# Decode attention in a hybrid decoder layer: one packed score tile for all heads, a lag of two sequences, values weighed inside the slab

### What is the reference?

```python
h = h + 0.5 * swiglu(rms_norm(h), w_ffn1...)                    # width 5632
u = rms_norm(h) @ w_in           # q, k, v (8 heads x 128) and 2 x 1024 columns for the convolution
# heads A: differential attention, 2 maps of 64 per head, ALiBi bias
#   w = softmax(s[map 0]) - lam * softmax(s[map 1]);  o = w @ v;  per-head RMS norm
# heads B: a * sigmoid(g) -> causal depthwise convolution of 31 taps -> group norm -> silu
h = h + concat(A, B) @ w_out
h = h + 0.5 * swiglu(rms_norm(h), w_ffn2...)
h = h + (p @ w_ple_proj) * sigmoid(rms_norm(h) @ w_ple_gate)
y = rms_norm(h)
```

### What was edited?

- Two heads share 32 partitions of a score tile, 16 each, so that one tile of 128 x 512 holds all eight heads. The stationary operand of a head is a window of 32 columns of the query tile, with zeros in the other head's 16; the even and the odd head of a pair accumulate into the same bank. Bias and maximum, exponential, transposes and copies run once per quarter where they ran twice, and values are weighed by four matmuls of 256 columns where there were eight of 128.
- The score tiles of two sequences are kept, so that values are weighed two sequences behind the scores where it was one. The window has 40 quarters where it had 36.
- The slabs are dealt out anew: one k slab in each of the first eight quarters; the v slabs in quarters 8 to 13, beside convolution slabs that begin at quarter 8; the last convolution slab falls in quarter 30.
- Within a quarter TensorE scores, transposes, takes the first half of the quarter's first slab, weighs the values, and takes the second half. In the ring a quarter has its keys first, then a slab, then its values, then a second slab if there is one.
- A v slab accumulates in the bank that also takes its transposes. GpSimd takes 27 (for the last convolution tile 16) of the 31 taps of the decoded tokens, VectorE the rest. The last convolution tile's norm moves from the output projection into the last sequence.

The core of the diff (renamed semaphores, tables and the ScalarE and VectorE orders are left out):

```diff
-POOL_TAPS = 23
+LAG = 2
+FIRST_CONV = GROUPS * LAG
+QUARTERS = GROUPS * (NB + LAG)
+POOL_TAPS = (27,) * 7 + (16,)
...
+def conv_step(t):
+
+    return divmod(t - FIRST_CONV, PERIOD)
+
+
+V_AT = {8: (0,), 9: (1,), 10: (2, 3), 11: (4,), 12: (5,), 13: (6, 7)}
+
+
+def slabs_at(t):
+
+    if t < 8:
+        return (t,)
+    c, r = conv_step(t)
+    conv = (16 + 2 * c + r,) if c < 8 and r < 2 else ()
+    return conv + tuple(8 + j for j in V_AT.get(t, ()))
+
+
+PROC = [k for t in range(QUARTERS) for k in slabs_at(t)]
...
+def splits_at(t):
+
+    if t < 7:
+        return slabs_at(t + 1)
+    if t == 7:
+        return slabs_at(8)[:1]
+    if t in V_AT:
+        return slabs_at(t)[1:] + slabs_at(t + 1)[:1]
+    c, r = conv_step(t)
+    if r == 0 and c < 8:
+        return (17 + 2 * c,)
+    return (18 + 2 * c,) if r == 2 and c < 7 else ()
...
+        coming = splits_at(t)
+        order += [("S", k) for k in coming[:1]]
+        if t == QUARTERS - 2:
+            order.append(("O", 0))
+        if b >= 0:
+            order += [("V", KV_SLOTS * b + 2 * q + e) for e in range(2)]
+        order += [("S", k) for k in coming[1:]]
     return order
...
-        S = place("S", [P, 2, KCOLS], offset=h_at)
+        S = [place(f"S{i}", [P, KCOLS], offset=h_at + 4 * KCOLS * i) for i in range(2)]
...
-        K_BANK, T_BANK = bank[0:2], bank[2:4]
-        O_BANK, D_BANK, G_BANK, H_BANK = bank[4], bank[5], bank[6], bank[7]
+        K_BANK, T_BANK, E_BANK = bank[0], bank[2], bank[3]
+        O_BANK = (bank[4], bank[1])
+        D_BANK, G_BANK, H_BANK = bank[5], bank[6], bank[7]
...
+        def window(b, head):
+            flat = Qb[b % QBUF][:, :, :].rearrange("p h n -> p (h n)")
+            at = 64 * (head // 2) + 16 * (head % 2)
+            return flat[:, at:at + 32]
...
-                    for half in range(2):
-                        nc.scalar.activation(S[:, half, cols], S[:, half, cols], ACT.Exp,
-                                             bias=e_bias[b % 2][:, half, g:g + 1],
-                                             accum_out=l_part[b % 2][:, half, g:g + 1]).then_inc(exped, 1)
+                    nc.scalar.activation(S[b % 2][:, cols], S[b % 2][:, cols], ACT.Exp,
+                                         bias=e_bias[b % 2][:, g:g + 1],
+                                         accum_out=l_part[b % 2][:, g:g + 1]).then_inc(exped, 1)
...
-                for half in range(2):
-                    vt.tensor_tensor_reduce(out=S[:, half, 512 * q:512 * q + 512], in0=K_BANK[half][:, :],
-                                            in1=bias_tab[:, half, :], scale=1.0, scalar=-3.0e38, op0=ALU.add,
-                                            op1=ALU.max, accum_out=g_max[:, half, q:q + 1]).then_inc(s_read, 1)
+                if b >= 2:
+                    dve.wait_ge(turned, PARTS * (b - 2) + TURN_AT[q] + 1)
+                vt.tensor_tensor_reduce(out=S[b % 2][:, 512 * q:512 * q + 512], in0=K_BANK[:, :],
+                                        in1=bias_tab[:, :], scale=1.0, scalar=-3.0e38, op0=ALU.add,
+                                        op1=ALU.max, accum_out=g_max[b % 2][:, q:q + 1]).then_inc(s_read, 1)
...
+            def sample_rest(c):
+
+                for n, k in enumerate(range(POOL_TAPS[c], TAPS)):
+                    rows = u_s[:, c, :, k:k + TS]
+                    if n == 0:
+                        vt.tensor_scalar(y_rest[:, :, :], rows, wdw[:, c, k:k + 1], None, ALU.mult
+                                         ).then_inc(s_rest, 1)
+                    else:
+                        dve.wait_ge(s_rest, RESTED[c] + n)
+                        vt.scalar_tensor_tensor(out=y_rest[:, :, :], in0=rows, scalar=wdw[:, c, k:k + 1],
+                                                in1=y_rest[:, :, :], op0=ALU.mult, op1=ALU.add).then_inc(s_rest, 1)
+
+            def sample_added(c):
+
+                dve.wait_ge(s_tapped, TAPPED[c + 1])
+                dve.wait_ge(s_rest, RESTED[c + 1] - 1)
+                ys = y_c[:, SEQ:NTOK].rearrange("p (s t) -> p s t", t=TS)
+                vt.tensor_tensor(ys, ys, y_rest[:, :, :], ALU.add).then_inc(s_rest, 1)
...
+            def v_half(j, e):
+                if e == 0 and j:
+                    pe.wait_ge(vtok_done, j)
+                half_of(2 * PROC_AT[8 + j] + e, E_BANK[:, 0:NTOK])
...
-                    for half in range(2):
+                    for odd_head in range(2):
                         for j in range(4):
-                            e = mm(K_BANK[half][32 * j:32 * j + 32, 256 * e2:256 * e2 + 256],
-                                   Qb[b % 2][:, 4 * half + j, :], keys[:, :, 4 * half + j, :], start=True, stop=True)
+                            head = 2 * j + odd_head
+                            e = mm(K_BANK[32 * j:32 * j + 32, 256 * e2:256 * e2 + 256], window(b, head),
+                                   keys[:, :, head, :], start=odd_head == 0, stop=odd_head == 1)
                     e.then_inc(k_used, 1)
...
+                n = PARTS * b + TURN_AT[g]
+                pe.wait_ge(exped, n + 1)
+                if n:
+                    pe.wait_ge(et_done, n)
+                if g == "new":
+                    e = nc.tensor.transpose(T_BANK[:, 0:P], S[b % 2][:, KCOLS - P:KCOLS], ident[:, :])
+                else:
+                    for i in range(4):
+                        at = 512 * g + P * i
+                        e = nc.tensor.transpose(T_BANK[:, P * i:P * i + P], S[b % 2][:, at:at + P], ident[:, :])
+                e.then_inc(turned, 1)
...
-                        for half in range(2):
-                            for j in range(4):
-                                e = mm(o_part(b, half, j), et_of(b, g)[:, half, 2 * e2 + i, 32 * j:32 * j + 32],
-                                       values[:, i, 4 * half + j, :], start=first and half == 0, stop=last,
-                                       skip_group_check=True)
+                        for j in range(4):
+                            e = mm(O_BANK[b % 2][32 * j:32 * j + 32, 0:2 * P], ET[g % 2][:, 2 * e2 + i, 32 * j:32 * j + 32],
+                                   values[:, i, 2 * j:2 * j + 2, :], start=first, stop=last, skip_group_check=True)
...
+            for t in range(FIRST_CONV):
+                if t == 7:
+                    k_slab(t)
+                score(*divmod(t, GROUPS))
+                if t < 7:
+                    k_slab(t)
             score_new(0)
+            score_new(1)
+            for t in range(FIRST_CONV, QUARTERS - GROUPS):
+                it, q = divmod(t, GROUPS)
+                b = it - LAG
+                c, r = conv_step(t)
+                hd = c - 1
+                slabs = slabs_at(t)
+                if it < NB:
+                    score(it, q)
+                if q == 0 and b >= 2:
+                    combine(b - 1)
+                turn(b, q)
+                if t - 1 in V_AT:
+                    v_turn(V_AT[t - 1][-1])
+                if r == 2 and 0 <= hd < HEADS:
+                    head_values(hd)
+                if slabs:
+                    any_half(slabs[0], 0)
+                if r == 0 and 0 <= hd < HEADS:
+                    head_scores(hd)
+                if r == 2 and 0 <= c - 1 < 7:
+                    conv_mean(c - 1)
+                weigh(b, q)
+                if slabs:
+                    any_half(slabs[0], 1)
+                if q == GROUPS - 1 and it < NB:
+                    score_new(it)
+                if r == 2 and 0 <= hd < HEADS:
+                    head_sum(hd)
+                if r == 1 and 0 <= hd < HEADS:
+                    head_turn(hd)
                 if q == 1:
+                    turn(b, "new")
+                if t == FIRST_CONV + 6:
+                    weigh_new(0)
+                if q == 2 and b:
+                    weigh_new(b)
+                if len(V_AT.get(t, ())) == 2:
+                    v_turn(V_AT[t][0])
+                if r == 2 and 0 <= c - 1 < 7:
+                    conv_var(c - 1)
+                if t == FIRST_CONV + 7:
+                    combine(0)
+                if len(slabs) == 2:
+                    for e in range(2):
+                        any_half(slabs[1], e)
...
             b = NB - 1
             combine(b - 1)
             turn(b, 0)
+            conv_mean(7)
             turn(b, 1)
             weigh(b, 0)
             turn(b, "new")
+            conv_var(7)
             turn(b, 2)
             weigh(b, 1)
             weigh_new(b)
```

More of the change, by code:

```diff
@@ L68 @@
 PERIOD = 3
-POOL_TAPS = 23
+LAG = 2
+FIRST_CONV = GROUPS * LAG
+QUARTERS = GROUPS * (NB + LAG)
+POOL_TAPS = (27,) * 7 + (16,)
+TAPPED = [sum(POOL_TAPS[:c]) for c in range(9)]
+RESTED = [sum(TAPS - n + 1 for n in POOL_TAPS[:c]) for c in range(9)]
 S_FFN1 = 0
@@ L100, in ring_order @@
+PROC = [k for t in range(QUARTERS) for k in slabs_at(t)]
+PROC_AT = {k: p for p, k in enumerate(PROC)}
+assert sorted(PROC) == list(range(N_WIN))
+def splits_at(t):
[9 more added lines that the diff above has]
```

(220 more changed lines are left out.)

644 lines of the change are left out of this document (182 added, 462 removed).

### What did one profiled run look like?

The page is one execution under the profiler, slowest core; times in us unless marked ns, Lnnn a source line. Parts: engine busy times, 40 slices in busy tenths (PEclk is TensorE's granted clock), DMA queues, the critical chain, the costliest instruction groups (busy, mean ns, idle before and its releaser), DMA issues. The chain is left out here.

```text
span 2696.4 us, 49978 instructions
## 1 busy us (share of the span) xinstructions
PE 2612.3 (97%) x20082; PEld 2544.1 (94%) x20082; DVE 1493.6 (55%) x2093; ACT 949.0 (35%) x1097; POOL 346.6 (13%) x610
## 2 busy tenths in 40 slices
PE   8999999999999999998888899999999999999998
PEld 7999999999999999977777799999999999999997
DVE  5555555555555654357786645555555555555654
ACT  5222322223222332345456443222222222222443
POOL 3000000000000120046786110000000000000222
PEclk9999999999999999999998999999999999999999
DMA  6444444444444457899999644444444444344342
GB/s 236 152 155 144 153 147 149 149 147 155 142 153 144 151 184 272 321 366 366 367 387 346 256 155 150 148 152 144 156 143 153 146 150 156 141 155 141 139 157 86
DMA packets 93556, 506.42 MB, mean 188 GB/s; under 512 B 10562, under 2 KB 10563, under 8 KB 53891
## 3 DMA queue, kind: packets, MB, share of 16 engines
q1 hardware_dynamic: 92306, 496.59, 50.8%
q0 software_dynamic: 1136, 8.32, 0.9%
HBM read 495.63 MB, written 9.23 MB: 187 GB/s over the span
## 5 line engine op out<-in xcount | busy, mean ns | idle before, releaser
L1668 PE MATMUL bank<-x_hi,w_hi 128*128 128x320 f32 x3456 | 1072.9, 310 | 21.6 <-DVE x_lo L1095 10.4
L1669 PE MATMUL bank<-x_lo,w_hi 128*128 128x320 f32 x3456 | 1070.1, 310 | 0.0
L1670 PE MATMUL bank<-x_hi,w_lo 128*128 128x320 f32 x3456 | 1070.0, 310 | 0.0
L1078 DVE TENSOR_TENSOR w_lo<-raw,w_hi 128x2048 fp32r<-128x2048 f32 x301 | 689.2, 2290 | 300.1 <-ACT w_hi L650 280.9
L650 ACT CAST w_hi<-raw 128x2048 fp32r<-128x2048 f32 x286 | 544.4, 1903 | 796.8 <-PE bank L1670 794.9
L1668 PEld LDWEIGHTS bank<-x_hi,w_hi 128*128 128x128 f32 x3456 | 650.5, 188 | 25.2 <-issue 14.1
L1669 PEld LDWEIGHTS bank<-x_lo,w_hi 128*128 128x128 f32 x3456 | 650.6, 188 | 0.4
L1670 PEld LDWEIGHTS bank<-x_hi,w_lo 128*128 128x128 f32 x3456 | 650.6, 188 | 0.0
L1668 PE MATMUL bank<-mid_hi,w_hi 128*128 128x320 f32 x1408 | 435.3, 309 | 1.0 <-DVE w_lo L1078 1.0
L1669 PE MATMUL bank<-mid_lo,w_hi 128*128 128x320 f32 x1408 | 435.1, 309 | 0.0
L1670 PE MATMUL bank<-mid_hi,w_lo 128*128 128x320 f32 x1408 | 435.1, 309 | 0.0
(11 more groups left out here) (218 smaller groups left out, 2031.6 us busy)
## 6 DMA issues: line engine op xcount, KB each, us to landing
raw<-slabs_ffn SPq DMA_DIRECT2D x263, 1024.0 KB, 4.7
raw<-k_pool SPq DMA_DIRECT2D x128, 512.0 KB, 6.5
raw<-v_pool SPq DMA_DIRECT2D x128, 512.0 KB, 6.1
raw<-slabs_in SPq DMA_DIRECT2D x64, 512.0 KB, 7.5
raw<-slabs_ple SPq DMA_DIRECT2D x18, 1024.0 KB, 4.7
raw<-slabs_out SPq DMA_DIRECT2D x16, 1024.0 KB, 6.5
raw<-slabs_in SPq DMA_DIRECT2D x8, 1024.0 KB, 4.8
h<-x_t SPq DMA_DIRECT2D x4, 640.0 KB, 9.6
```

What stands on the lines that cost most here:

```text
L1078: vt.tensor_tensor(w_lo[n % 2][:, :, :], raw[n % 4][:, :].rearrange("p (k n) -> p k n", n=P), w_hi[n % 2][:, :, :].bitcast(F32), ALU.subtr ...
L1668: mm(out, w_hi[w2][:, t, :], xh, start=start, stop=False)
L1669: mm(out, w_hi[w2][:, t, :], xl, start=False, stop=False)
L1670: return mm(out, w_lo[w2][:, t, :], xh, start=False, stop=stop)
```

### How fast was the old version?

| | |
|---|---|
| median of 3 runs | 2702.09 us (2699.84 to 2706.2) |
| profiled execution, its span | 2696.4 us |
| PE busy | 2612.3 us (97%) |
| DVE busy | 1493.6 us (55%) |
| ACT busy | 949.0 us (35%) |
| POOL busy | 346.6 us (13%) |
| read from HBM, over the span | 495.63 MB, 187 GB/s |

### What was predicted before the run?

TensorE was taken to bound quarters with two slabs, the DMA engines those with one convolution slab or none. The window's 8 us less plus 4 us for value slots made 12 us, giving 2690 us, range 2672 to 2705.

### Did it help?

New time over old: 1.002, so close to no change.

The changed kernel takes 2705.39 us (median of 20 runs, 2700.51 to 2710.4) where the kernel before takes 2700.14 us beside it (20 runs, 2693.62 to 2708.62): a ratio of 1.002, 95% interval 1.0013 to 1.0028. It is slower by about 5 us.

The account below looks back on a forecast made before the run.

Parts of the forecast that it names:

- 476 us before and 468 after: Window summed by quarters: 64 + 78 + 312 + 22 us before, 72 + 117 + 234 + 45 after, 8 us less.
- 4 us for freer value slots: Weighing between the slab's halves frees value slots sooner; 4 of 22 us of TensorE's waits for values and keys won.
- halved transposes and exponentials: In most quarters, halving transposes (1.04 us per quarter), exponentials and copies buys almost nothing.
- the price of those quarters: Convolution stage: 18 quarters of 4.67 slots at 13.0 us each, DMA-bound, 234 us; before, 24 such quarters, 312 us.
- The six quarters with v slabs: Quarters with v slabs: 6 at 19.5 us, TensorE-bound, 117 us; before, 4 at 19.5, 78 us.
- The eight quarters with k slabs: One k slab each at 9.0 us, TensorE-bound with DMA nearly full, 72 us; before, 4 quarters at 16, 64 us.
- The eight quarters of values alone: Quarters of two slots: 8 at 5.6 us, 45 us; before, 4 at 5.6, 22 us.
- The route named for the other side: V slabs wait at one shared bank, 2.5 us for each of eight: 20 us back, 2710 us; slower overall given 0.18.

### Why was the prediction wrong?

The main cause of the outcome, 5 us slower where 12 us faster was forecast: in the stage with the convolution slabs, where the DMA engines set the pace, ring slots came free late, so that the engines ran at 358 GB/s where the kernel before reached 371. The one queue that issues all transfers waited 4.3 us for slots in each quarter (the scoring of four pages and the weighing of four), 3.2 before; across the changed kernel and six edits of its order the stage was always 168 to 170 us plus the sum of these waits. Two things in the new order of the work hold slots. ScalarE and VectorE split the second half of the next slab only behind the norm's work, about 3 us later than need be (5.1 us after the first half, where 2.1 us is possible), and in the one queue the transfers behind it wait along; with that split alone put earlier the kernel took 2694.5 us instead of 2705.4. And TensorE weighs values between the halves of a slab, before they have landed; it stands, the second half and the next scores come later, and their key slots with them; with the values alone moved behind the slab it took 2691.5 us. With the split, the sum of the decoded tokens' convolution taps and the read of the scores of the new keys all put earlier, and the values left between the halves, the stage ran at 389 GB/s and took 225.7 instead of 246.5 us, and the kernel 2686.8 us.

By stages the window had been priced at 476 us before and 468 after, less 4 us for freer value slots; it measured 486.1 and 502.8. Taken as changes, the stage with the v slabs missed by 10.6 us, the convolution stage by 7.4, the k slabs by 3.7 and the values alone by 3.1, and the 4 us did not come; the projection behind the window, which was not priced, gave 6.3 us back. The stage with the v slabs missed by the most, but the most was held in the convolution stage: 20.8 us came off there by reordering alone, more than the 17 us between the forecast and the outcome.

Point by point:

- That the quarters with one convolution slab or none are bound by the DMA engines, and that halved transposes and exponentials buy next to nothing there, was right: TensorE is busy 210 of 247 us, and the transposes fell from 1.04 to 0.66 us without a gain in the stage.
- The step that failed is the price of those quarters: 18 at 13.0 us, 234 us, taken from the kernel before as the DMA engines' own speed. They took 246.5 us, 13.7 each. Of the 12.5 us 3.8 are a misreading of the old rate, which the timeline gives as 13.2 (317.1 us for 24 quarters). The rest is that this rate was no property of the transfers, but of the order in which slots came free; the forecast carried it over to a new order without asking which engine frees each slot, and when. With the order mended they took 225.7 us, 12.5 each, so the old rate was not the limit either.
- The second step that failed: that weighing between a slab's halves frees value slots sooner and wins 4 us was wrong in sign. The value slots did come free sooner (the queue waited 0.8 us per quarter for them, 2.1 before), but weighing behind the slab is 12 us better by the ratios: between the halves the values are not there yet, and the second half is work that would have covered the wait. In the profiled executions 7.2 us of the gain fall in the stage with the v slabs (129.5 against 122.3 us), 5.9 of them in the first quarter with values (25.8 against 19.9 us), and 9.2 in the convolution stage; the values-only stage gives 1.5 back. With the other three orders mended, the convolution stage gained nothing from moving the values (229.6 against 225.7 us), and only some 6 us in the stage with the v slabs were left.
- The six quarters with v slabs were put at 19.5 us each, 117 us, and took 129.5. 5.9 of the 12.5 us are the early weighing in the first of them: 4.5 us of waits for values against 1.1 with the values behind the slab, and a lower granted clock after the first wait (0.80 against 1.00). Of the rest, 3.6 us are matmuls for the prompt's heads and the norm, which the sum left out, and 2.7 us waits at the bank that the v slabs share.
- The eight quarters with k slabs were put at 72 us and took 77.9, of which eight times 9.1 is 72.8 and 2.8 the lower clock of that execution (1.2 GHz in its first scores and first slab). The forecast gain was there: 267 GB/s became 309.
- The eight quarters of values alone were put at 45 us and took 48.9, at 318 GB/s instead of 361, with 10.3 us in which TensorE waits for ScalarE's copies of the transposed attention weights. In the six edits they took 48.7 to 50.4 us; the cause is left open.
- The output projection was not priced. It ends 6.3 us sooner after its first matmul (1194.8 against 1201.1 us). The last convolution tile's norm has left it, and TensorE's waits there for VectorE's low parts of the activations fell from 5.7 to 0.6 us; no run tests that link. It takes back over a third of the 16.7 us that the window lost (502.8 against 486.1 us).
- The route named for the other side, 2.5 us of waiting for each of eight v slabs at their shared bank, 20 us in all, a price that no row stood behind, did not happen: TensorE waited 1.4 us for their reads and 1.3 us for their copies. The loss came by a route that was not named, so that the time fell near this rival's side without its mechanism.

The new waits in front of matmuls mislead. The largest is 16.1 us in front of the norm's mean; taking it away alone gave 6 us, while putting the split early alone gave 10 us and left 15.3 us of that wait standing.

The Trainium skill (Perfetto Trace Analysis, section Identifying Performance Opportunities) says that the same gap repeating on the engine that should be saturated can mean that buffers are too few. Here the share of the DMA engines fell below 0.8 at seven places of the convolution stage. With the same five slots a new order took the share over the stage from 0.94 to 1.00, so the order alone was enough; more slots were not tried.

The Trainium skill (DMA: Bandwidth & Descriptors, section Bandwidth) says that in transfers from HBM the HBM side, about 358 GB/s for a core, is what binds; the same section gives that figure as the share of each core when both cores of a pair stream. One core runs here, so the share of two is not tested; without its condition the rule does not hold in this trace, where the changed kernel's 358 GB/s rose to 389 over 226 us by reordering alone, and the measurement decides.

### What carries over to other kernels?

Where the DMA engines bind, list for every ring slot the instruction that frees it and where it stands in its engine's order; a small late instruction (a 1.2 us split behind a norm) starves them more than a large wait on an engine with slack. A rate taken from the old order is not a constant of the transfers: add up how long the issuing queue waited for slots (76.0 of the 317.1 us here) before pricing with it, and price the new order by its own releases. Consume a buffer when it has landed, not as early as the program can name it: work that needs nothing new belongs in front of the consumer that has to wait.

### What did the runs show of the hardware?

- One core read from HBM at 389 GB/s on average over 226 us, with transfers of 512 KB; 358 and 371 GB/s in the same stage of the other kernels were no limit.
- 32 matmuls of 256 columns into 32-column groups took 1.93 us, as did 64 of 128 columns (1.95 us): with the same columns in all, half as many instructions saved nothing.
- When the issuing queue let 5.2 us pass between two transfers, the DMA engines still showed a share of 1.03 and 0.90 in the two 4 us slices over it and fell to 0.59 only in the next: the loss appears behind its cause.
- After TensorE had stood 3.1 us for values, its granted clock averaged 0.80 from 1095 to 1112 us; where it stood 1.1 us in the same quarter, the clock stayed at 1.00.
